# The attention result split by ACT, its halves added by POOL, and turned on PE in pairs of heads

### What does this kernel compute?

```python
p = jax.nn.softmax(scores, axis=-1).astype(v.dtype)
return jnp.einsum('bhqk,bqkd->bqhd', p, v_sel)
...
yb = sparse_attention(q, k, b_v, qi, ki, wi)
ob = rmsnorm(yb.reshape(bsz, seq, B_HEADS, B_KV_DIM), gb).reshape(bsz, seq, B_WIDTH)
mixed = jnp.concatenate([oa * jax.nn.silu(a_z), ob * jax.nn.silu(b_z)], axis=-1)
x = x + jnp.einsum('bse,ed->bsd', mixed, w_out[l])
```

### What was edited?

ACT's copy of a `pv` bank (128 partitions, 4 heads) becomes four copies of 64 partitions and two heads each, which put the high and the low half of each head on the same partitions, with even heads on partitions 0 to 63 and odd ones on 64 to 127. POOL adds the two into `yT`, which is now two pairs of heads. PE transposes the two pairs with the identity, where it multiplied four heads by `fold`. POOL's program now goes: add of the first half of tile t, `finish_b` of tile t-1, add of the second half of tile t.

```diff
--- before.py
+++ after.py
@@ -182,7 +182,6 @@
         negdist = place("negdist", [P, S], F16)
         near = place("near", [P, TOPK], F32)
         ident = place("ident", [P, P], F32)
-        fold = place("fold", [P, DH], F32)
         nat = place("nat", [P, 2, BANK], F32)
         ysq = place("ysq", [P, B_W], F32, at=top[0] - 8 * BANK)
         yz = place("yz", [P, B_W], F32, at=top[0] - 4 * BANK)
@@ -191,7 +190,8 @@
         khat = place("khat", [P, 2, 2, DH], F32)
         q_sq_tmp = place("q_sq_tmp", [P, B_W], F32, at=zone_k)[:, :]
         assert zone_k + 4 * B_W <= top[0]
-        yT = place("yT", [P, 4, P], F32, at=top[0])
+        yT = place("yT", [P, 2, P], F32)
+        y_parts = place("y_parts", [P, 2, 2, P], F32, at=top[0])
         wT_sgu = place("wT_sgu", [P, G, P], F32)
         q_in = [place("q_in0", [P, B_W], F32, at=zone_k), place("q_in1", [P, B_W], F32, at=top[0])]
         vg_row = place("vg_row", [P, A_W], F32)
@@ -323,8 +323,8 @@
         cand_ready = sem("cand_ready")
         succ_wanted = sem("succ_wanted")
         succ_ready = sem("succ_ready")
-        fold_ready = sem("fold_ready")
-        yT_copied = sem("yT_copied")
+        y_parts_done = sem("y_parts_done")
+        yT_added = sem("yT_added")
         yT_done = sem("yT_done")
         y_half = sem("y_half")
         y_gated = sem("y_gated")
@@ -586,8 +586,6 @@
             pool.wait_ge(setup_step, 1)
             pool.affine_select(out=ident[:, :], in_=ident[:, :], compare_op=ALU.not_equal, fill=1.0, base=0,
                                pattern=[[-1, P]], channel_multiplier=1).then_inc(ident_ready, 1)
-            pool.wait_ge(ident_ready, 1)
-            pool.tensor_tensor(fold[:, :], ident[:, 0:DH], ident[:, DH:P], ALU.add).then_inc(fold_ready, 1)
             pool.memset(nhalf[:, :], -0.5).then_inc(setup_step, 1)
             for h in range(H):
 
@@ -696,8 +694,21 @@
                 factor = half_rstd[:, t:t + 1] if t >= FREE else 1.0
                 pool.tensor_scalar(yr[:, :], yr[:, :], factor, 1.0, ALU.mult, ALU.mult).then_inc(y_step, 1)
 
-            for t in range(T):
-                finish_b(t)
+            def add_parts(t, half):
+
+                n = 2 * t + half
+                pool.wait_ge(y_parts_done, n + 1)
+                if n > 0:
+                    pool.wait_ge(yT_done, n)
+                pool.tensor_tensor(yT[:, :, :], y_parts[:, 0, :, :], y_parts[:, 1, :, :],
+                                   ALU.add).then_inc(yT_added, 1)
+
+            for t in range(T):
+                add_parts(t, 0)
+                if t > 0:
+                    finish_b(t - 1)
+                add_parts(t, 1)
+            finish_b(T - 1)
 
 
         @block.scalar
@@ -932,13 +943,18 @@
                              ps_tp[tp_slot[("p", t, h, g)]][:, 0:P * nb].rearrange("p (b s) -> p b s", b=nb)
                              ).then_inc(pT_hi_done, 1)
 
-            def copy_yT(t, half):
+            def split_y(t, half):
 
                 n = 2 * t + half
                 act.wait_ge(pv_done, 2 * (n + 1))
                 if n > 0:
-                    act.wait_ge(yT_done, n)
-                act.copy(yT[:, :, :], pv_bank(n).rearrange("p (h s) -> p h s", h=4)).then_inc(yT_copied, 1)
+                    act.wait_ge(yT_added, n)
+                heads = pv_bank(n).rearrange("p (h s) -> p h s", h=4)
+                for odd in range(2):
+                    for low in range(2):
+                        last = act.copy(y_parts[HALF * odd:HALF * (odd + 1), low, :, :],
+                                        heads[HALF * low:HALF * (low + 1), odd:4:2, :])
+                last.then_inc(y_parts_done, 1)
 
             def y_square(t):
                 act.wait_ge(y_half, 2 * (t + 1))
@@ -971,9 +987,9 @@
                     if h == Q_AT and t + 1 < T:
                         hi_q(t + 1)
                     if h == 0 and t > 0:
-                        copy_yT(t - 1, 1)
+                        split_y(t - 1, 1)
                     if h == 4:
-                        copy_yT(t, 0)
+                        split_y(t, 0)
                     hi_pT(t, h)
                     if m + 1 < T * H:
                         exps(*divmod(m + 1, H))
@@ -981,7 +997,7 @@
                         hi_w(KB * O2 + m - W_FROM)
                     if h == 2 and t > 0:
                         y_square(t - 1)
-            copy_yT(T - 1, 1)
+            split_y(T - 1, 1)
             y_square(T - 1)
             hi_mix(T - 1)
 
@@ -1158,7 +1174,7 @@
                 if j == 4 * EARLY:
                     pe.wait_ge(proj_evac, UNITS)
                 if j > 0 and j % 2 == 0:
-                    pe.wait_ge(yT_copied, j // 2)
+                    pe.wait_ge(y_parts_done, j // 2)
                 out_cols = slice(2 * P * (j % 2), 2 * P * (j % 2 + 1))
                 for b in range(t + 1):
                     for i, part in enumerate((xT_hi, xT_lo)):
@@ -1170,12 +1186,10 @@
             def turn_y(t, half):
 
                 n = 2 * t + half
-                pe.wait_ge(yT_copied, n + 1)
+                pe.wait_ge(yT_added, n + 1)
                 bank = tp(("y", t, half))
-                if n == 0:
-                    pe.wait_ge(fold_ready, 1)
-                for h in range(4):
-                    mm = pe.matmul(bank[:, DH * h:DH * (h + 1)], yT[:, h, :], fold[:, :], start=True, stop=True)
+                for pair in range(2):
+                    mm = pe.transpose(bank[:, P * pair:P * (pair + 1)], yT[:, pair, :], ident[:, :])
                 mm.then_inc(yT_done, 1)
 
             def mT(t, g):
```

### Where does the old version spend its time?

One profiled execution on the slowest core, in us unless ns is written; L12 is line 12 of the kernel. 1 busy time (PEld: TensorE's weight loads), 2 busy tenths in 40 slices (PEclk: granted clock), 3 DMA queues, 4 the chain that ended last, 5 costly groups with the idle time before them and its releaser, 6 DMA issues.

```text
span 591.5 us, 9077 instructions
## 1 busy us (share of the span) xinstructions
PE 560.3 (95%) x3038; PEld 476.9 (81%) x3038; DVE 453.3 (77%) x1198; ACT 382.7 (65%) x743; POOL 100.2 (17%) x172
## 2 busy tenths in 40 slices
PE   8999999999999999999997997999989899999987
PEld 7997888788788888888886876778878788888876
DVE  4885878998799999998893558878787878657631
ACT  5866677669998878897774546646545555555510
POOL 2750000124221134420000002012020010102020
PEclk9999999999999999999998996999989999999999
DMA  8723100112311112311112253020202011020122
GB/s 233 250 73 90 37 18 19 37 56 88 107 36 53 38 36 55 90 40 50 54 72 90 92 187 95 19 89 20 90 19 86 22 31 48 13 72 1 41 67 71
DMA packets 39981, 39.68 MB, mean 67 GB/s; under 512 B 6144, under 2 KB 28160, under 8 KB 39936
## 3 DMA queue, kind: packets, MB, share of 16 engines
q1 hardware_dynamic: 38896, 39.11, 22.0%
q10 hardware_dynamic: 1040, 0.00, 0.1%
HBM read 30.72 MB, written 8.39 MB: 66 GB/s over the span
## 4 chain that ended last, share of the span: by engine, by line
PE 82%; DVE 10%; ACT 4%; issue 3%; POOL 0%; DVEq 0%; POOLq 0%; ACTq 0%
PE ps_proj L1029 42%; PE ps_proj L1195 11%; PE ps_proj L1165 5%; PE ps_lg L1057 5%; PE ps_lg L1056 5%; PE ps_tp L1150 4%; PE ps_lg L1195 2%; DVE lo_f L1657 1%; PE ps_tp L1114 1%; DVE xT_lo L1667 1%; PE ps_lg L1006 1%; PE ps_tp L1188 1%; PE ps_tp L1046 1%; PE ps_tp L1178 1%; DVE xT_hi L1638 1%
## 5 line engine op out<-in xcount | busy, mean ns | idle before, releaser
L1029 PE MATMUL ps_proj<-w_hi,xT_hi 128*128 128x512 f32 (+1 forms) x432 | 165.0, 382 | 2.0 <-DVE w_lo L1335 2.0
L1029 PE MATMUL ps_proj<-w_lo,xT_hi 128*128 128x512 f32 (+1 forms) x432 | 161.6, 374 | 0.0
L1029 PE MATMUL ps_proj<-w_hi,xT_lo 128*128 128x512 f32 (+1 forms) x432 | 161.4, 374 | 0.0
L866 ACT ACTIVATE ps_lg<-score,cand 128x768 f32<-128x768 f32 (+2 forms) x96 | 96.1, 1001 | 11.1 <-DVE cand L1427 11.0
L1029 PEld LDWEIGHTS ps_proj<-w_hi,xT_hi 128*128 128x128 f32 x432 | 81.8, 189 | 15.0 <-DVE w_lo L1335 2.6
L1029 PEld LDWEIGHTS ps_proj<-w_lo,xT_hi 128*128 128x128 f32 x432 | 81.6, 189 | 15.0
L1029 PEld LDWEIGHTS ps_proj<-w_hi,xT_lo 128*128 128x128 f32 x432 | 81.9, 190 | 12.5
L931 ACT CAST xT_hi<-ps_tp 128x512 fp32r<-128x512 f32 (+3 forms) x96 | 43.8, 483 | 68.8 <-PE ps_tp L1150 68.6
L1667 DVE TENSOR_TENSOR xT_lo<-ps_tp,xT_hi 128x512 fp32r<-128x512 f32 (+3 forms) x96 | 50.8, 552 | 35.0 <-ACT xT_hi L931 34.7
L1150 PE MATMUL ps_tp<-ident,lo_f 128*128 128x128 f32 x288 | 44.9, 278 | 10.9 <-DVE hi_f L1684 5.8
L915 ACT ACTIVATE lo_f<-lo_f,negmax 128x128 f32<-128x128 f32 (+7 forms) x64 | 50.3, 785 | 1.6 <-DVE negmax L1657 1.4
(11 more groups left out here) (172 smaller groups left out, 1089.7 us busy)
## 6 DMA issues: line engine op xcount, KB each, us to landing
stage<-in_w_in_dram SPq DMA_DIRECT2D x48, 256.0 KB, 2.6
x_in<-in_x_dram SPq DMA_DIRECT2D x8, 512.0 KB, 5.7
lo_f<-in_x_dram SPq DMA_DIRECT2D x7, 512.0 KB, 4.0
out_dram<-lo_f SPq DMA_DIRECT2D x7, 512.0 KB, 3.5
q_scratch<-nat SPq DMA_DIRECT2D x8, 256.0 KB, 2.1
q_in<-q_scratch SPq DMA_DIRECT2D x8, 256.0 KB, 3.6
stage<-in_w_out_dram SPq DMA_DIRECT2D x8, 256.0 KB, 2.6
z_scratch<-nat SPq DMA_DIRECT2D x8, 256.0 KB, 2.0
```

The lines of the kernel that those rows point to most:

```text
L866: act.activation(ps_lg[i % 2][:, 0:keys(t)], score[:, sc_off[t]:sc_off[t] + keys(t)], ACT.Sign, bias=cand[:, t:t + 1].bitcast(F32), scale= ...
L1029: mm = pe.matmul(ps_proj[u % 2][:, 0:n], a[:, k, rows], b[:, k, 0:n], start=(k == 0 and i == 0), stop=(k == KB - 1 and i == 2))
```

### How fast was the old version?

| | before |
|---|---|
| median of 3 runs | 593.59 us (592.86 to 594.03) |
| the profiled execution | 593.43 us, span 591.5 us |
| PE busy | 560.3 us, 95% of the span |
| DVE busy | 453.3 us, 77% |
| ACT busy | 382.7 us, 65% |
| POOL busy | 100.2 us, 17% |
| chain that ended last | PE 82%, DVE 10%, ACT 4%, issue 3% |

### What did the forecast say?

PE was taken as nearly full in the attention stage, without slack behind `mix_b`. Waits of +20.3 us and savings of -5.0 us, tile 0's first half about even, gave +15.3 us; some might be won back: 608 us, range 599 to 618.

### What happened to the run time?

The edit cost 6.9% of the run time.

The changed kernel took 634.44 us as the median of 4 runs (633.02 to 635.85), the kernel before 593.62 us (592.86 to 594.03) on the same chip. The ratio is 1.0686, with a 95% interval of 1.0656 to 1.0716: slower by 41 us.

What follows compares the result with a forecast made beforehand.

Steps and rivals of the forecast that it cites:

- mix_b starts 2.9 us later: DVE, attention stage: `finish_b`, queued behind POOL's add, ends near 518.2, so `mix_b` starts 2.9 us later than 515.32.
- PE stands still some 2.9 us longer in seven tiles, 7 x 2.9 = +20.3 us: PE behind `mix_b` and `y_rows`: no slack, so the delay becomes PE waiting in seven tiles, +20.3 us.
- the eight turns of the second halves keep their gain, 8 x 0.62 = -5.0 us: PE's turns in second halves: two transposes replace eight matmul instructions, saving 0.62 us in each of eight, -5.0 us.
- The size of ACT's pieces: ACT's copy of a `pv` bank: a 256-column piece between 0.3 and 0.59 us, taken as 0.4; four end near 513.75.
- The way to the other side: DVE and PE waits overlap existing idle time, `mix_b` mostly off PE's path: about 587 us; chance of faster 0.06.

### Why was the prediction wrong?

The direction and the main cause were foreseen, the size was not: 608 us with a range of 599 to 618 was forecast, and 634.4 us was measured, 41 us slower where 14 were forecast.

In what follows each tile has two stretches, marked by the start of ACT's copy (or of its first piece). The one from head 4 to head 0 of the next tile holds the turn of the first half and DVE's `mix_b`, which applies the factors that POOL's `finish_b` prepares; the one from head 0 to head 4 holds the turn of the second half. In both, DVE's `y_rows` reads the turned rows and so frees the PSUM bank that PE needs next. Of the 41 us, 34.2 came up in the first kind and 4.8 in the second, the rest ahead of the first mark and at the end.

**Main cause.** POOL now does `finish_b` of the tile before only after it has added the first half of the present tile. DVE's `mix_b` waits for it (18.7 us in 8 waits, where it had waited once for 1.5 us), and `y_rows` stands behind `mix_b`. With a wait that holds up `finish_b` as the only thing added to the kernel before, it took 633.09 us, 39.5 us slower. With that order alone put back in the changed kernel, it took 610.97 us, 23.5 us less than 634.4. The two numbers need not agree: the second cost, that of ACT's four pieces, falls in part into the same wait, and the wait that was added to the kernel before held `finish_b` up longer than the change did (3.16 us against 2.27 us behind ACT's start, in tile 6), with a fall of TensorE's clock twice as long behind it (6.8 us against 3.4).

**The step "mix_b starts 2.9 us later".** Right: in tile 6 it started 6.04 us after ACT's first piece, where it had started 3.18 us after ACT's copy, so 2.86 us later, and PE went on 2.86 us later behind it.

**The step "PE stands still some 2.9 us longer in seven tiles, 7 x 2.9 = +20.3 us".** This is the term that was mis-sized. From head 4 to head 0 the kernel lost 34.2 us in sum, 4.9 us for each of the seven tiles. Most of the rest is TensorE's clock, for which the sum had no term: in tile 6 PE stood idle for 3.17 us and was granted 1.2 GHz for 3.4 us, of which it had work for 2.86, which cost 1.4 us. With 22 transposes whose result nobody reads put into the wait in each of the seven tiles, so that PE was at work for most of it, the clock stayed at 2.4 GHz there, these stretches lost 22.5 us, 3.2 per tile, close to the 2.9 forecast, and the kernel took 625.72 us instead of 634.4, in spite of 154 instructions more. The clock thus cost at least 8.7 us.

**The step "the eight turns of the second halves keep their gain, 8 x 0.62 = -5.0 us".** Wrong in sign. The stretch from head 0 to head 4 grew by 4.8 us over seven tiles, about 0.7 us each. The prediction charged ACT's pieces and POOL's add only in the first halves. In the second halves, too, ACT's copying stands ahead of the split of the probabilities, and 0.9 us more of it delays the row maximum, `y_rows` and PE. With the copy alone cut in four, and all else as before, the kernel took 610.94 us, 17.4 us slower; its stretches from head 0 to head 4 grew by 4.9 us, as in the change, and those from head 4 to head 0 by 10.8 us, again in part by the clock. The saving itself is nearly worthless: with the two transposes alone in the kernel before (the sum of the halves left out), it took 591.77 us, 1.6 us or 0.26% less (0.04% to 0.48%) in both halves together, where the forecast had 5.0 us in the second halves alone. PE waits right behind the shorter turn, 0.36 us for `y_rows` in tile 6 of that kernel.

**The size of ACT's pieces.** 0.4 us was taken for one, 0.37 was measured; four took 1.50 us. The Trainium skill (VectorE: DVE Perf Modes, The TRN2 errata) gives a ScalarE read from PSUM a fixed 172 cycles and one per column at 1.2 GHz; an estimate from it is 0.57 us for 512 columns and 0.36 us for 256. The trace agrees: 0.59 us and 0.37 us. Halving the partitions saved nothing: casts by ACT out of PSUM on all 128 partitions, in the kernel before, took 0.589 us for 512 columns and 0.376 for 256. So four pieces pay the fixed part four times and read twice the columns.

**The way to the other side** that was named, 587 us with `mix_b` off PE's path, did not come about: in each of tiles 1 to 7 the stretch with `mix_b` grew by 3.9 to 6.1 us. Even without the order's cost and without the pieces, the transposes gave 1.6 us.

**What stays open.** The costs do not add: 39.5 us for the late `finish_b` and 17.4 for the pieces make 56.9, and the change with both lost 41. In the change the pieces' delay of the row maximum runs at the same time as POOL's `finish_b`, and in tile 6 there is one fall of the clock for both, half as long as behind the late `finish_b` alone; how much each of these gives was not separated. Why idle times of 0.74 and 1.08 us were enough for the clock to fall in tile 6 of the kernel with the four pieces, while the 1.02 us of the kernel before at the same place was followed by 1.00, was not settled either.

### What carries over to other kernels?

When work is added to an engine that is idle four fifths of the time, look at what it puts behind it in program order: here POOL, busy 17% of the time, came to hold up DVE and PE because a ready job was queued behind one whose input came late. Where PE already waits for an engine, price any new wait twice, once for the time and once for the slower clock after it, and do not count a saving on PE unless what PE waits for next also comes sooner. Cutting one ACT copy by partitions makes it dearer, as the fixed part of each instruction is paid again, even on an engine with idle time, if the copy stands ahead of work on the path.

### What did the runs show of the hardware?

The granted clock fell with idle times of very different lengths, and not at the same point of them. In the change it fell 2.6 us into an idle time of 3.17, which is 0.55 us before PE went on; with `finish_b` held up in the kernel before, 3.8 us into one of 4.75, 0.9 us before PE went on; with ACT's copy in four pieces, 0.35 us after PE had gone on, behind idle times of 0.74 and 1.08 us with 1.5 us of work between them (all in tile 6). It stayed at 1.2 GHz for 3.4, 6.8 and 3.4 us, most of it with PE at work, where it costs. Twenty-two transposes of the identity, 2.56 us of useless work in the gap, kept it at 2.4 GHz and paid for themselves. An ACT copy of 64 partitions and 256 columns out of PSUM took 0.37 us, as much as a cast of 128 partitions and 256 columns (0.376), and one of 128 partitions and 512 columns 0.59 us.
